# RWKV rounds: scalar engine's work reordered, and one negation moved to the vector engine

## What was changed

The scalar engine takes its streams in the order of the other engines (chain, inverse, products), and the negation of `rw u` for n = 0 is done by the vector engine, as for the other chunks.

```diff
         for r in range(-1, 16):
-            streams = [chain(e, r) if r >= 0 else none]
-            second = [inverse(e, r + 1) if r < 15 else none]
-            third = [products(e, r + 2) if r < 14 else aside(e, r)] * (2 if r < 15 else 1)
-            streams += third + second if e.name == "act" else second + third
+            streams = [chain(e, r) if r >= 0 else none, inverse(e, r + 1) if r < 15 else none]
+            streams += [products(e, r + 2) if r < 14 else aside(e, r)] * (2 if r < 15 else 1)
             while [g for g in streams if next(g, "end") != "end"]:
                 pass
@@ act_rw_chain
         for n in range(NT):
             yield
-            if n == 0:
-                a.wait_ge(*at("mm", "rw u", i, 0))
-                a.act(RS(1), bank("rw u", i, 0)[:, 0:128], ACT.Copy, scale=-1.0).then_inc(
-                    a.inc(s, "out", "rw u", i, 0), 1)
             yield
             yield
@@ dve_rw_chain
             yield
-            if n:
-                v.wait_ge(*at("mm", "rw u", i, n))
-                v.ts(RS(1), bank("rw u", i, n)[:, 0:128], -1.0, None, MUL).then_inc(
-                    v.inc(s, "out", "rw u", i, n), 1)
+            v.wait_ge(*at("mm", "rw u", i, n))
+            v.ts(RS(1), bank("rw u", i, n)[:, 0:128], -1.0, None, MUL).then_inc(v.inc(s, "out", "rw u", i, n), 1)
             if 0 < n < NT - 1:
```

## The program it belongs to

```python
def wkv7_step(state, inp):
    r, w, k, v, a, b = inp
    sa = jnp.einsum('...ij,...j->...i', state, a)
    state = (state * w[..., None, :] + sa[..., :, None] * b[..., None, :]
             + v[..., :, None] * k[..., None, :])
    y = jnp.einsum('...ij,...j->...i', state, r)
    return state, y

def rwkv7_bidir_branch(p, mu, w0, w2, a0, a2, k_k, k_a, r_k, lnx_g, lnx_b):
    shifted = jnp.stack([shift_prev(pf), shift_next(pf)])
    q = pf[None] + mu[:, None, None, :] * (shifted - pf[None])
    r, k, v, wd, ad = jnp.split(q, RWKV_SPLITS, axis=-1)
    ...
    _, y = lax.scan(wkv7_step, init, xs)
    ...
```

## The kernel as it stood

| | us |
|---|---|
| time before, median of 3 (5110.45 to 5112.68) | 5112.25 |
| time of the profiled execution | 5112.68 |
| its span | 5110.9 |
| PE busy | 4774.2 (93%) |
| DVE busy | 2628.2 (51%) |
| ACT busy | 876.3 (17%) |
| POOL busy | 146.7 (3%) |
| from 3950 to 4860, the RWKV rounds: PE busy | 820.47 of 910.00 |
| the same: DVE busy | 499.66 |
| the same: ACT busy | 297.44 |

### One profiled run, no edit

The page is one execution under the profiler, slowest core; times in us unless marked ns, Lnnn a source line. Parts: engine busy times, 40 slices in busy tenths (PEclk is TensorE's granted clock), DMA queues, the critical chain, the costliest instruction groups (busy, mean ns, idle before and its releaser), DMA issues.

```text
span 5110.9 us, 58533 instructions
## 1 busy us (share of the span) xinstructions
PE 4774.2 (93%) x25036; PEld 3647.4 (71%) x25036; DVE 2628.2 (51%) x4445; ACT 876.3 (17%) x1550; POOL 146.7 (3%) x228
## 2 busy tenths in 40 slices
PE   8999998989998997999999999899998898899989
PEld 6886445778787885565555688678877787788744
DVE  5675875344535465462443556554654555555401
ACT  0001113121111002211221100010001333333210
POOL 0000000000000000000000000000000111111000
PEclk9998999999999998999999999998998999999999
DMA  6523441004222221112111222222221000000021
GB/s 230 180 91 58 70 63 42 1 9 99 93 82 74 87 84 59 53 33 66 42 42 42 83 87 87 74 83 66 83 83 37 1 1 1 1 1 1 23 89 41
DMA packets 284931, 311.78 MB, mean 61 GB/s; under 512 B 7168, under 2 KB 277632, under 8 KB 281472
## 3 DMA queue, kind: packets, MB, share of 16 engines
q1 hardware_dynamic: 284672, 308.04, 20.5%
HBM read 305.92 MB, written 2.10 MB: 60 GB/s over the span
## 4 chain that ended last, share of the span: by engine, by line
PE 52%; DVE 3%; ACT 3%; issue 1%; DMA 0%; SPq 0%; DVEq 0%; ACTq 0%
PE ps L341 18%; PE ps L265 13%; PE ps L816 4%; PE ps L829 2%; PE ps L803 1%; PE ps L2075 1%; PE ps L2872 1%; PE ps L310 1%; PE ps L2890 1%; PE ps L836 1%; PE ps L1794 1%; PE ps L2615 1%; PE ps L464 1%; PE ps L1783 1%; PE ps L2801 1%
## 5 line engine op out<-in xcount | busy, mean ns | idle before, releaser
L265 PE MATMUL ps<-main,w 128*128 128x512 f32 (+1 forms) x2832 | 1243.4, 595 | 42.7 <-DMA w<-in_ffn_wg 18.7
L341 PE MATMUL ps<-main 128*128 128x256 f32 x5136 | 1139.2, 379 | 0.0
L341 PEld LDWEIGHTS ps<-main 128*128 128x128 f32 x5136 | 975.5, 190 | 133.1
L265 PEld LDWEIGHTS ps<-main,w 128*128 128x128 f32 x2832 | 542.5, 195 | 667.4 <-issue 637.6
L341 PE MATMUL ps<-main,w 128*128 128x256 f32 x3872 | 863.9, 379 | 1.5 <-DVE main L409 1.5
L341 PEld LDWEIGHTS ps<-main,w 128*128 128x128 f32 x3872 | 736.2, 190 | 105.9 <-issue 4.3
L428 DVE TENSOR_TENSOR main<-main,ps 128x512 f32<-128x512 f32 x164 | 112.8, 688 | 417.0 <-PE ps L341 416.8
L816 PE MATMUL ps<-main,w 128*128 128x128 f32 x1536 | 221.7, 292 | 26.6 <-ACT main L843 24.8
L816 PEld LDWEIGHTS ps<-main,w 128*128 128x128 f32 x1536 | 199.6, 203 | 39.9 <-ACT main L843 22.4
L829 PE MATMUL ps<-main 128*128 128x128 f32 x1440 | 182.8, 280 | 16.5 <-ACT main L849 16.5
L654 DVE SCALAR_TENSOR_TENSOR main<-main,params_sb 128x512 f32<-128x512 f32 x256 | 192.5, 752 | 9.1
(11 more groups left out here) (451 smaller groups left out, 5037.6 us busy)
## 6 DMA issues: line engine op xcount, KB each, us to landing
w<-in_w_in SPq DMA_DIRECT2D x58, 1024.0 KB, 5.9
w<-in_e_w_in SPq DMA_DIRECT2D x28, 1024.0 KB, 5.0
main<-in_ada_w SPq DMA_DIRECT2D x24, 1024.0 KB, 4.9
w<-in_ffn_wg SPq DMA_DIRECT2D x22, 1024.0 KB, 6.3
w<-in_ffn_wu SPq DMA_DIRECT2D x22, 1024.0 KB, 6.3
w<-in_o_w_in SPq DMA_DIRECT2D x20, 1024.0 KB, 5.4
w<-in_ffn_wd SPq DMA_DIRECT2D x16, 1024.0 KB, 5.1
w<-in_w_up SPq DMA_DIRECT2D x16, 1024.0 KB, 5.6
```

The source lines that it names most:

```text
L265: i = pe.mm(PS[b][:, 0:n], wv[:, k, f * 128:(f + 1) * 128], g.X(kg + k), start=kg + k == 0, stop=kg + k == g.nk - 1)
L341: t = pe.mm(PS[b][:, 256 * half:256 * half + 256], weight[:, m, :], x(m), start=m == 0, stop=m == n - 1)
```

## Measured

Run time went up by 0.59%.

The changed kernel takes 5139.41 us (median of 4 runs, 5138.68 to 5149.88) against 5112.47 us before (4 runs): slower by about 27 us between the medians. The ratio of the runs is 1.0059 with a 95% interval of 1.0046 to 1.0072: small, but clear of 1. Its executions fall into two groups, near 5139 us at a mean granted clock of 0.959 to 0.960 and near 5149 us at 0.957 to 0.958, and the profiled one (5150.72 us, span 5148.9, clock 0.958) belongs to the upper; so the trace shows some 11 us more than the median.

The account below looks back on a forecast made before the run. The tensor engine was taken as busy nearly all the time in the RWKV stage, losing only short waits in a fixed work order. 42 + 11 − 16.5 − 6 = +30 us on 5112 gave 5142 us, range 5118 to 5164.

Parts of the forecast that it names:

- The stand at level m = 8 of the inverse: Level m = 8: r's L2808 now follows both L849 copies; vector, then tensor engine stand still, 15 × 2.8 = 42 us lost.
- The copies at level m = 16: Level m = 16: L849 copies come ahead of the transposed copies, so the 16.5 us L829 waits on them go.
- The start of a round: Round start: later negation nearly cancels against the earlier end of the 1.65 us wait; 0.4 us a round back, 6 us.
- The clock: Behind the m = 8 stand: spells at granted clock 0.53, estimated 1.5 us in half of the rounds, 11 us lost.
- The sum: Whole kernel: 42 + 11 − 16.5 − 6 = +30 us, so 5142 us.
- The forecast other side: Vector engine makes up its delay before the tensor engine needs it, both gains stay: 5112 − 22 = 5090 us; faster given 0.08.

## Looking back

### Why the forecast of 5142 us, slower, held, and where its steps missed

The main cause: in the new order the scalar engine's half of r's token shift (L2808) comes behind two copies (L849) that wait for the tensor engine. The vector engine, which completes the shift (L2813), therefore stands about 2.7 us a round, and behind it the tensor engine stands 32.0 us in 14 rounds before the product with the triangular inverse (L3109) and 2.4 us in one more. With that one piece issued a step earlier the changed kernel took 5094.25 instead of 5139.41 us; with that one piece moved behind the copies, and nothing else, the kernel before went from 5111.51 to 5182.14 us.

- **The stand at level m = 8 of the inverse, forecast at 15 × 2.8 = 42 us.** The mechanism held, and the vector engine's wait was read well: 2.72 us in one round (at 4390.05), 44.2 us in all, of which 3.2 us stayed when r's half was issued early. As a price for the tensor engine it was over-sized: 32.0 us before L3109 and 2.4 before L829, since the tensor engine still had products of L816 and L803 to run while the vector engine already stood. The Trainium skill (PSUM — Partial Sum Buffer, Engine vs sequencer instructions) calls the queues of ScalarE and VectorE strictly first in, first out. The trace agrees: the product that the chain's add L3164 reads ended at 4386.00, and L3164 ran at 4390.71, right behind L2813.
- **The copies at level m = 16, forecast to give back 16.5 us.** Right: the product L829 no longer waits on the copies L849 at all; with r's half early its wait is 0.0.
- **The start of a round, forecast to give back 6 us.** Missed: the waits there came to about +0.6 us. Before L816 22.6 us came back, but the product behind the negation (L3119) waits 22.1 us more (9.3 to 31.4), and 1.1 us net went to its neighbours (the head sums L2790 +2.4, the state product L3099 −1.3). The step failed by counting the negation's delay alone on its side. With the new order and the negation left on the scalar engine, L3119 waited 16.9 us, 7.6 more than before: the table load of the sigmoid ahead of the negation, which in six rounds had run while the scalar engine waited for the tensor engine's product, now ran behind that wait, so the sigmoid came 1.3 us later in those rounds. The move of the negation added the other 14.5 us, less than the forecast's 15 × 1.25 = 19. Nor could a smaller wait before L3119 have been kept: from the sigmoid over the exponentials and k's square to L2790 runs a second path of 7.3 to 7.5 us, on the scalar engine for the most part. With the negation left there, L3119 waited 14.5 us less than in the changed kernel and L2790 15.5 us more, and the kernel took 5139.6 us, the same as the changed one.
- **The clock, forecast at +11 us, 1.5 us in half of the rounds.** The profiled execution bears this out for the products L829 right behind the stand: behind 8 of 15 stands they took 3.14 to 3.73 instead of 2.00 us, one of them at a granted clock of 0.56 (4391.6 to 4395.2 us). All matmuls together were busy 21.5 us longer there. For the median an estimate is 8.5 us: 27 us less 18.5 us, if the waits of the profiled execution hold for the others too.
- **The sum.** The stand was forecast some 8 us too high (42 against 34.4) and the start of a round some 7 us too low (−6 against +0.6). That the total of +30 us came so near the measured +27 is in part luck: these two misses nearly cancel.
- The forecast other side, 5090 us if the vector engine made up its delay, did not come: the vector engine's stand of 2.72 us left the tensor engine standing 2.28 us in the same step. Without the stand the kernel took 5094.25 us, 17 us less than before, where that sum had 22.

The move of the negation is not the main cause in the changed kernel, though it is expensive in the old order: there it alone took 5144.47 us, because the load of the exponentials' table then waited for the vector engine (19.2 us in 14 rounds), and the L843 copies behind it came later.

Not settled: why the lower clock follows some stands and not others (with the new order alone, stands of the same 2.28 us slowed L829 behind 3 of 15), why the sigmoid's table load changed sides with the order, and why the profiled execution of the changed kernel has 11 us more than its median.

### What to carry to other kernels

When streams are interleaved on an in-order engine, look at each reordered instruction for who waits for it, not only for what it waits for: here a short operation with ready inputs was put behind a copy that waits, and another engine's whole queue stood behind it. Such a piece goes ahead of the waiting ones, which turned some 27 us lost into some 17 us won. And before counting a wait as won, follow the other path that starts at the same place to where the two meet, and look whether a table load changes sides of a wait.

### What the runs showed of the hardware that was not expected

A table load of the scalar engine took 1283 ns each time. The Trainium skill (ScalarE: Activation LUTs, What ACT_TABLE_LOAD costs) gives the same 1283 ns for the load. What it cost these kernels depended on which side of a wait it stood. The load for the exponentials was hidden ahead of the wait (0.3 us of idle time in 16); with only the negation moved off the scalar engine it came behind it, where the engine stood 19.2 us first and then loaded.

The lower clock followed some stands of the tensor engine and not others of the same length. In one round a stand of 2.28 us (up to 4391.05), after a stretch at full clock, was followed by a granted clock of 0.56 over 3.6 us, in which 16 matmuls of L829 took 3.47 us; behind another stand of 2.28 us the clock stayed at 1.00 and they took 2.00 us (4037.7 to 4039.7).
